# The output projection as two pairs of units with three seven-product steps, and h turned in pairs through SBUF

## The chip, the cores and the metric

The kernel runs on one core of a Trainium2 chip. The metric is the time of one execution in device microseconds (us); the median of three runs stands for a kernel. TensorE multiplies matrices, VectorE and ScalarE prepare and finish its operands, GpSimd copies small blocks, and SyncE issues the loads from HBM.

## The reference, cut to what matters

One decoder layer over 256 tokens of width 2048, in float32. The part that the change touches is the output projection, the residual and the entry of the MLP:

```python
merged = sum(sigmoid(gate_j) * (o_j @ w_branch[j]) for j in range(4))
h = x + merged @ w_out                       # 2048 x 2048
v = rms_norm(h, g_mlp)
h = h + square(relu(v @ w_up)) @ w_down      # 2048 x 8192 and 8192 x 2048
```

After it come a gated embedding (`w_pg`) and a last RMSNorm.

## The kernel before, in words

**Units and tiles.** A weight matrix is cut into units of 512 output columns; a unit takes eight tiles of 256 rows, each 128 x 1024 in SBUF. Tiles pass through a ring of four slots. For each tile SyncE loads the raw values, ScalarE rounds a high part (`split_hi`, L456), VectorE subtracts it to get the low part (`split_lo`, L463), and TensorE makes twelve products of 128x128 by 128x512: two blocks of rows, two halves of the tokens, and three products each (high by high, high by low, low by high). ScalarE and VectorE split three tiles ahead of TensorE (`AHEAD`), and ScalarE may overwrite a slot only when TensorE has used it.

**Order.** Each engine has its own instruction queue and runs it strictly in the order written out in the code; semaphores join the queues. A wait on one engine holds back all that stands behind it on that engine.

**Output projection before.** Its four units (`U_WO`) run nearly one after the other: `place` and `ENTRY` put six tiles of the first unit ahead of two of the second, then the rest. TensorE uses `products` (L480 to L482), 12 products for every tile. After each unit VectorE adds the sum in PSUM to `h` (L2058), cuts the new 512 columns of `h` into 32x32 turned blocks in PSUM (`turn_h`, `strips`, L539), ScalarE puts the blocks in place (`blocks`, L550, sixteen copies), scales and rounds them (`hidden_hi`, L520, four pieces by `g_mlp`), and VectorE makes the low part (`hidden_lo`, L530). So three of the four units of `v` are ready when the MLP begins, and the fourth is turned during the first MLP pair.

**MLP.** It runs in four rounds of four pairs (p = 0 and 1 by `w_up`, p = 2 and 3 by `w_down`). A pair takes two units together, tile by tile, in sixteen steps i = 0 to 15: row block j of unit c, in the order (0,0), (0,1), ... (5,0), (5,1), (6,0), (7,0), (6,1), (7,1). At a *short step* (j = 2 or 5, two tiles at once) TensorE makes 7 block products of three matmuls, 21, where two plain tiles take 24. For it VectorE makes four weight combinations (`t_raw`, L2150, L2153, L2154), ScalarE their high parts (L1369), VectorE their low parts (L2139), and the four sums of the token blocks are needed as well (`up_token_sums`, L2093 and L2085 to L2088; high part L1417 on ScalarE; low part L2184 on VectorE). VectorE declares the first tile of a short step split only when the combinations are made.

In the first MLP pair the only short step is j = 5 (`SHORT_FIRST`), so that its sums have ten steps in which to be made; the sums for j = 2 are first used in the next pair.

**Pairs that turn.** Pairs 1 and 2 of a round, and the last pair of all (`final`, called the final pair here), turn two units of 512 columns through SBUF: VectorE cuts strips (`unit_turn`, L2100, at steps 0 and 3), GpSimd moves the first eight blocks (L1518) and ScalarE the other eight (L1343, four at a time at steps 3, 4, 6, 7), ScalarE rounds (`unit_hi`, L1350, steps 5 and 9), VectorE makes the low part (`unit_lo`, L2111, steps 6 and 10). The final pair turns `h` for the gated embedding in this way and has short steps at j = 2 and 5, and adds its product to `h` (L2208 and, at steps 13 and 15, L2216).

Of the kernel before, what the change touches and what calls it, by code (L numbers as in the profile page):

```python
# [25 lines left out]
P = 128  # L26
# [101 lines left out]
SHORT_FIRST = (5,)  # L128


def short_steps(g, p):

    return SHORT_FIRST if p == 0 and isinstance(g, int) and g == 0 else SHORT[p]


def short_count(g, p, e, times, plus):

    if isinstance(g, int) and g == 0:
        return times * (sum(len(short_steps(0, q)) for q in range(p)) + e) + plus
    return g * (times * SHORT_ALL) + (times * (SHORT_BEFORE[p] + e - len(SHORT[0]) + len(SHORT_FIRST)) + plus)  # L140
# [4 lines left out]
LEAD, BETWEEN = TPU - 2, 2  # L145
# [8 lines left out]
ENTRY = two_units(LEAD, BETWEEN)  # L154
ENTRY_PG = two_units(TPU // 2, TPU // 2)


def place(n, j):

    return ENTRY[n * TPU + j] if n < 2 else (n, j)  # L160

# [4 lines left out]


def lag(n):

    return BETWEEN - 1 if n == 1 else 0  # L170


def hybrid_layer(nc, a, out):
    ctx = ExitStack()
    with ctx:
# [138 lines left out]
        junk = at(rd[0], [D])  # L314
# [20 lines left out]
        whole = at(t_at, [TK, S])  # L335
# [71 lines left out]
        dve = sem("dve_step")  # L407
        up_sums = sem("up_sums")
# [90 lines left out]
        def pair_tile(g, p, i):  # L499

            n, j = divmod(2 * TPU * p + i, TPU)
            return g * (2 * NCH) + (U_FF + n), j

# [132 lines left out]
        def _(sp):  # L636
# [108 lines left out]
            for n in range(NCH):  # L745
                for j in range(TPU):
                    m, kj = place(n, j)
                    load_tile(sp, U_WO + n, j, tile(a["w_out"], m * TPU + kj))
                if n == 0:

                    sp.wait_ge(sg["merged_done"], NCH)
                    sp.dma_start(h[:, :, :], a["x"].rearrange("(t p) d -> p t d", p=P)).then_inc(h_in, 16)

            def pair_loads(g, p):
                for i, (j, c) in enumerate(PAIR_ORDER):
                    n = 2 * p + c
                    src = tile(a["w_up"], g * (NCH * TPU) + (n * TPU + j)) if n < NCH else\
                        tile(a["w_down"], g * TPU + ((n - NCH) * (NFG * TPU) + j))
                    u, jj = pair_tile(g, p, i)
                    load_tile(sp, u, jj, src)  # L760

            for p in range(PAIRS):
                pair_loads(0, p)
# [26 lines left out]
        def _(pe):  # L790
# [231 lines left out]
            for n in range(NCH):  # L1022
                for j in range(TPU):
                    m, kj = place(n, j)
                    g = G_WO + m
                    if m == 0 and kj in (0, TPU - 2):
                        pe.wait_ge(tp_lo, TP_M + (NCH if kj else NCH - 1))
                    products(pe, U_WO + n, j, g, g % 2, m_hi, m_lo, kj * TK, kj == 0, kj == TPU - 1)

# [6 lines left out]
            def pair_of_units(g, p):  # L1036

                up = p < PAIRS // 2
                x_hi_, x_lo_ = (v_hi, v_lo) if up else (f_hi, f_lo)
                s_hi, s_lo = (up_high, up_low) if up else (dn_high, dn_low)  # L1040
                first_pair = p == 0 and isinstance(g, int) and g == 0
                steps = short_steps(g, p)
                if first_pair:
                    pe.wait_ge(tp_lo, TP_H + NCH - 1)
                else:
                    pe.wait_ge(temps_free, g * PAIRS + p)
                if p == 0:
                    pe.wait_ge(grp_free, g * (4 * NCH) + (2 * G_FF - 2))
                for i, (j, c) in enumerate(PAIR_ORDER):
                    u, jj = pair_tile(g, p, i)  # L1050
                    s = jj % RING
                    if p == 0 and i == 1:
                        pe.wait_ge(grp_free, g * (4 * NCH) + 2 * G_FF)
                    if p == PAIRS // 2 and i in (0, TPU, TPU + TPU // 2):
                        pe.wait_ge(tp_lo, g * NCH + (TP_FF + {0: NCH - 2, TPU: NCH - 1}.get(i, NCH)))
                    if first_pair and i == 2 * SHORT_FIRST[0]:
                        pe.wait_ge(tp_lo, TP_H + NCH)
                    half = lambda x, k, tt: x[:, 2 * j + k, tt * P:(tt + 1) * P]
                    if j in steps:
# [15 lines left out]
                        if up:  # L1075
# [21 lines left out]
            for p in range(PAIRS):  # L1097
                pair_of_units(0, p)
# [3 lines left out]
            pe.wait_ge(temps_free, NFG * PAIRS)  # L1102
# [40 lines left out]
        def _(act):  # L1143
# [173 lines left out]
            def hidden_hi(k):  # L1317
                quad_hi(act, TP_H + k, side_of(TP_H + k), v_hi[:, 4 * k:4 * k + 4, :], g_mlp[:, 4 * k:4 * k + 4])

# [7 lines left out]
            for n in range(NCH):  # L1327
                for j in range(TPU):
                    split_hi(act, U_WO + n, j + AHEAD)
                    if n == 0:  # L1330
                        turned(j - 1, TP_M + NCH - 1, (NCH - 1) % 2)
                    if n == 0 and j == 5:
                        merged_hi(NCH - 1)
                    t = j - lag(n)
                    if n:
                        turned(t, TP_H + n - 1, side_of(TP_H + n - 1))
                    if n and t == 4:
                        hidden_hi(n - 1)

# [6 lines left out]
            def unit_hi(tp, c, dst):  # L1346

                act.wait_ge(tp_in, tp + 1)
                act.wait_ge(half_in, tp + (1 - TP_FF))
                act.activation(dst.rearrange("p k t -> p (k t)"), relu[c][:, :], ACT.Copy).then_inc(tp_hi, 1)  # L1350

            def pair_of_units(g, p, final=False):

                first_pair = p == 0 and isinstance(g, int) and g == 0
                tiles = [2 * j for j in short_steps(g, p)]
                for i in range(2 * TPU):
# [30 lines left out]
                    if i == UNIT_ENDS[1] and p < 2:  # L1387
                        relu_square(0, p)
                    if p in (1, 2) or final:
                        tp = TP_P if final else g * NCH + (TP_FF + 2 * (p - 1))  # L1390
                        if i == 1 and not final:
                            relu_square(1, p - 1)
# [10 lines left out]
                        if i in (5, 9):  # L1403
                            c = int(i == 9)
                            k = 4 * (c if final else 2 * (p - 1) + c)
                            unit_hi(tp + c, c, (v_hi if final else f_hi)[:, k:k + 4, :])
# [5 lines left out]
                    if first_pair:  # L1412
                        turned(i, TP_H + NCH - 1, side_of(TP_H + NCH - 1))
                        if i in (2, 4):
                            e = int(i == 2)
                            act.wait_ge(up_sums, i // 2)
# [9 lines left out]
                        if i == 9:  # L1426
                            act.wait_ge(var_done, 2)
                            act.activation(rstd[:, 1, :], ssq[:, 1, :], ACT.Sqrt).then_inc(std_done, 1)
                        if i == 12:
                            act.wait_ge(rstd_done, 2)  # L1430

            for p in range(PAIRS):
# [68 lines left out]
        def _(gp):  # L1501
# [13 lines left out]
            for q in range((NFG + 1) * NCH):  # L1515
                gp.wait_ge(strips_done, TP_FF + q + 1)
# [8 lines left out]
        def _(v):  # L1525
# [496 lines left out]
            def hidden_lo(k):  # L2022
                quad_lo(v, TP_H + k, side_of(TP_H + k), v_lo[:, 4 * k:4 * k + 4, :], v_hi[:, 4 * k:4 * k + 4, :],
                        g_mlp[:, 4 * k:4 * k + 4])

# [25 lines left out]
            def turn_h(k, tp):  # L2051

                strips(v, side_of(tp + k), lambda tt: h[:, tt, k * C:(k + 1) * C])

            def add_residual(n, par):

                hc = h[:, :, n * C:(n + 1) * C]
                v.tensor_tensor(hc, acc[par][:, :].rearrange("p (t n) -> p t n", t=TT), hc, ALU.add)\  # L2058
                    .then_inc(grp_free, 2)

            for n in range(NCH):
                for j in range(TPU):
                    split_lo(v, U_WO + n, j + AHEAD)
                    m, kj = place(n, j)
                    if kj == TPU - 1:
# [365 lines left out]
```

## Time and profile before

| | |
|---|---|
| median of 3 runs | 1551.68 us (1551.67 to 1551.78) |
| profiled execution | 1551.78 us |
| its span in the trace | 1550.0 us (1.78 us lie outside it) |
| TensorE busy | 1541.4 us, 99% of the span, 7105 matmuls |
| VectorE busy | 1269.4 us, 82% |
| ScalarE busy | 955.1 us, 62% |
| GpSimd busy | 287.4 us, 19% |
| granted clock of TensorE | 0.999 of full speed |

The times of matmuls in the trace overlap, since they are pipelined and their ends are modelled: a matmul is listed with 0.39 us, but the next one starts long before it ends. The pace of TensorE is therefore read from start to start. For VectorE, ScalarE and GpSimd, start and duration can be taken as they stand, and a bracket behind a row gives the idle time ahead of it and who ended it.

### The profile page before, as it was taken

What the parts mean: (1) busy time and instruction counts of PE and PEld (TensorE: products, weight loads), DVE (VectorE), ACT (ScalarE), POOL (GpSimd) and SP (SyncE); (2) the same over time, 40 slices, a digit from 0 to 9 for tenths busy, and PEclk for the clock granted to TensorE, in tenths of its full rate; (3) what the DMA queues carried; (4) which work ended last, traced back from release to release, by engine and by line L of the source; (5) the groups of instructions that cost most, each with busy time, mean ns of one, the idle gap of its engine ahead of it and who ended that gap; (6) DMA issues with size and microseconds to landing.
All of it is one profiled execution on the core that took longest, in us unless ns stands there. A gap on an engine that the chain in (4) does not pass through costs nothing.

```text
span 1550.0 us, 20497 instructions
## 1 busy us (share of the span) xinstructions
PE 1541.4 (99%) x7105; PEld 1272.5 (82%) x7105; DVE 1269.4 (82%) x1554; ACT 955.1 (62%) x1308; POOL 287.4 (19%) x407
## 2 busy tenths in 40 slices
PE   9999999999999999999999999999999999999998
PEld 8888887878878888888888888888888888888887
DVE  6679988768999867996689888889879888889965
ACT  6564466655444555666778844776458755776754
POOL 0222276543000000000004200330004200423300
PEclk9999999999999999999999999999999999999999
DMA  9765567565666667876656656565655665556663
GB/s 329 265 198 192 156 206 236 191 214 177 195 215 205 190 230 278 277 248 244 200 192 195 197 193 215 190 207 189 202 204 190 204 212 187 189 195 204 229 199 127
DMA packets 93761, 324.17 MB, mean 209 GB/s; under 512 B 10864, under 2 KB 14448, under 8 KB 93296
## 3 DMA queue, kind: packets, MB, share of 16 engines
q1 hardware_dynamic: 93536, 322.88, 62.7%
q8 instruction: 44, 0.72, 0.2%
q14 instruction: 37, 0.30, 0.1%
q10 hardware_dynamic: 144, 0.26, 0.1%
HBM read 312.62 MB, written 10.49 MB: 208 GB/s over the span
## 4 chain that ended last, share of the span: by engine, by line
PE 99%; ACT 0%; ACTq 0%; issue 0%; POOL 0%; DVE 0%; POOLq 0%
PE ps L480 17%; PE ps L481 17%; PE ps L482 17%; PE ps L1033 15%; PE ps L1032 15%; PE ps L1034 15%; PE ps L811 0%; PE ps L1123 0%; PE ps L1122 0%; PE ps L1124 0%; PE ps L814 0%; PE ps L817 0%; PE ps L895 0%; PE ps L920 0%; PE ps L971 0%; PE ps L795 0%
## 5 line engine op out<-in xcount | busy, mean ns | idle before, releaser
L456 ACT ACTIVATE sb<-sb 128x1024 fp32r<-128x1024 f32 x525 | 551.8, 1058 | 465.4 <-PE ps L482 265.4
L463 DVE TENSOR_TENSOR sb<-sb,sb 128x1024 fp32r<-128x1024 f32 x498 | 609.0, 1234 | 171.9 <-ACT sb L456 163.9
L480 PE MATMUL ps<-sb,sb 128*128 128x512 f32 (+1 forms) x1152 | 448.3, 389 | 0.0
L481 PE MATMUL ps<-sb,sb 128*128 128x512 f32 (+1 forms) x1152 | 445.5, 387 | 0.0
L482 PE MATMUL ps<-sb,sb 128*128 128x512 f32 (+1 forms) x1152 | 445.4, 387 | 0.0
L1032 PE MATMUL ps<-sb,sb 128*128 128x512 f32 x997 | 387.8, 389 | 0.0
L1033 PE MATMUL ps<-sb,sb 128*128 128x512 f32 x997 | 387.8, 389 | 0.0
L1034 PE MATMUL ps<-sb,sb 128*128 128x512 f32 x997 | 387.8, 389 | 0.0
L1518 POOL COPY sb<-sb 32x256 f32<-32x256 f32 x160 | 139.7, 873 | 943.0 <-DVE sb L2100 937.0
L480 PEld LDWEIGHTS ps<-sb,sb 128*128 128x128 f32 x1152 | 216.3, 188 | 49.1 <-issue 4.2
L482 PEld LDWEIGHTS ps<-sb,sb 128*128 128x128 f32 x1152 | 216.3, 188 | 44.2
L481 PEld LDWEIGHTS ps<-sb,sb 128*128 128x128 f32 x1152 | 216.3, 188 | 43.0
L1034 PEld LDWEIGHTS ps<-sb,sb 128*128 128x128 f32 x997 | 187.2, 188 | 38.8
L1032 PEld LDWEIGHTS ps<-sb,sb 128*128 128x128 f32 x997 | 187.2, 188 | 38.8
L1033 PEld LDWEIGHTS ps<-sb,sb 128*128 128x128 f32 x997 | 187.2, 188 | 38.8
L576 POOL COPY sb<-sb 32x256 f32<-32x256 f32 (+1 forms) x112 | 76.0, 679 | 188.8 <-DVE sb L568 184.4
L596 POOL COPY sb<-sb 32x192 f32<-32x192 f32 x128 | 70.7, 552 | 49.2 <-PE ps L924 31.4
L1369 ACT ACTIVATE sb<-sb 128x1024 fp32r<-128x1024 f32 x54 | 57.4, 1062 | 21.1 <-DVEq L2155 13.9
L1343 ACT ACTIVATE sb<-sb 32x256 f32<-32x256 f32 x160 | 66.4, 415 | 4.3 <-DVE sb L2100 2.0
L2139 DVE TENSOR_TENSOR sb<-sb,sb 128x1024 fp32r<-128x1024 f32 x54 | 65.5, 1255 | 0.0
L2145 DVE TENSOR_TENSOR sb<-sb,sb 128x1024 fp32r<-128x1024 f32 x27 | 32.9, 1217 | 31.7 <-ACT sb L456 31.7
L550 ACT ACTIVATE ps<-ps 32x256 f32<-32x256 f32 x144 | 50.5, 351 | 5.5 <-DVE ps L539 3.6
(274 smaller groups left out, 1066.0 us busy)
## 6 DMA issues: line engine op xcount, KB each, us to landing
sb<-in_w_gate SPq DMA_DIRECT2D x128, 512.0 KB, 3.8
sb<-in_w_up SPq DMA_DIRECT2D x128, 512.0 KB, 3.9
sb<-in_w_down SPq DMA_DIRECT2D x128, 512.0 KB, 4.1
sb<-in_w_mix SPq DMA_DIRECT2D x56, 512.0 KB, 4.1
sb<-in_w_branch SPq DMA_DIRECT2D x32, 512.0 KB, 4.7
sb<-in_w_out SPq DMA_DIRECT2D x32, 512.0 KB, 4.2
sb<-in_w_pg SPq DMA_DIRECT2D x32, 512.0 KB, 4.3
gate_mem<-sb SPq DMA_DIRECT2D x16, 512.0 KB, 5.3
```

The lines of the kernel that those rows point to most:

```text
L456: act.activation(whi[:, j % RING, :], raw[:, j % RING, :], ACT.Copy).then_inc(hi_done, 1)
L463: eng.tensor_tensor(wlo[:, j % RING, :], raw[:, j % RING, :], whi[:, j % RING, :].bitcast(F32), ALU.subtract).then_inc(lo_done, 1)
L480: pe.matmul(o, xh, w_h, start=first and k == 0, stop=False)
L481: pe.matmul(o, xh, w_l, start=False, stop=False)
L482: mm = pe.matmul(o, xl, w_h, start=False, stop=last and k == TK - 1)
L576: ins = gp.tensor_copy(dst[32 * r:32 * r + 32, :, :, 32 * q:32 * q + 32], lane_strips(n, blocks)[32 * q:32 * q + 32, r])
L596: ins = gp.tensor_copy(dst[32 * r:32 * r + 32, :, 32 * q:32 * q + 32], src[32 * q:32 * q + 32, r])
L1032: pe.matmul(o, xh, w_h, start=start, stop=False)
L1033: pe.matmul(o, xh, w_l, start=False, stop=False)
L1034: return pe.matmul(o, xl, w_h, start=False, stop=stop)
L1343: ins = act.activation(*pair_block(c, m), ACT.Copy)
L1518: ins = gp.tensor_copy(*pair_block(q % 2, i))
```

## The change

The four units of the output projection become two pairs of units in the form of the MLP pairs, numbered p = -2 (first output pair) and p = -1 (second output pair). The first has one short step (j = 5), the second two (j = 2 and 5). The token sums of `merged` for them are made in the first output pair, in buffers of their own in the region of `o_hi` and `o_lo`. The units of `h` are no longer turned in PSUM one by one: two are turned through SBUF in the second output pair (after the first has ended) and two in the first MLP pair, by the steps of the pairs that turn, with rounding and low part scaled by `g_mlp` in four pieces. The first MLP pair has its one short step at j = 2 where it was at j = 5; its token sums for j = 2 are made at step 0 of that pair, those for j = 5 at step 8. The squares for the RMSNorm move on ScalarE from steps 5 and 6 to steps 7 and 8, and their scratch space moves to the free region.

The diff, cut to its core:

```diff
-SHORT_FIRST = (5,)
+SHORT_FIRST = (2,)
+SHORT_OUT = [(5,), (2, 5)]
+OUTS = len(SHORT_OUT)
...
-        junk = at(rd[0], [D])
+        junk = at(rb[0], [D])
```

On SyncE:

```diff
-            for n in range(NCH):
-                for j in range(TPU):
-                    m, kj = place(n, j)
-                    load_tile(sp, U_WO + n, j, tile(a["w_out"], m * TPU + kj))
-                if n == 0:
-
-                    sp.wait_ge(sg["merged_done"], NCH)
-                    sp.dma_start(h[:, :, :], a["x"].rearrange("(t p) d -> p t d", p=P)).then_inc(h_in, 16)
...
+                    if p < 0:
+                        src = tile(a["w_out"], (n + NCH) * TPU + j)
...
+                    if p == -OUTS and i == TPU - 1:
+                        sp.wait_ge(sg["merged_done"], NCH)
+                        sp.dma_start(h[:, :, :], a["x"].rearrange("(t p) d -> p t d", p=P)).then_inc(h_in, 16)
```

On TensorE:

```diff
+                x_hi_, x_lo_ = (m_hi, m_lo) if p < 0 else (v_hi, v_lo) if up else (f_hi, f_lo)
+                s_hi, s_lo = (out_high, out_low) if p < 0 else (up_high, up_low) if up else (dn_high, dn_low)
...
+                if p == -OUTS:
+                    pe.wait_ge(tp_lo, TP_M + NCH - 1)
+                    pe.wait_ge(grp_free, 2 * G_WO - 2)
...
+                    if p == -OUTS and i == 1:
+                        pe.wait_ge(grp_free, 2 * G_WO)
+                    if p == -OUTS and i == 2 * SHORT_OUT[0][0]:
+                        pe.wait_ge(tp_lo, TP_M + NCH)
...
-                    if first_pair and i == 2 * SHORT_FIRST[0]:
-                        pe.wait_ge(tp_lo, TP_H + NCH)
+                    if first_pair and i in (0, TPU, TPU + TPU // 2):
+                        pe.wait_ge(tp_lo, TP_H + {0: NCH - 2, TPU: NCH - 1}.get(i, NCH))
...
+                        if p < 0:
+                            pe.wait_ge(out_sums_lo, 1 if p == -OUTS else len(SEVEN))
```

On ScalarE:

```diff
+                if scale is not None:
+                    for k in range(4):
+                        ins = act.activation(dst[:, k, :], relu[c][:, k * S:(k + 1) * S], ACT.Copy, scale=scale[:, k:k + 1])
...
+                hidden = p == -1 or first_pair
...
-                    if p in (1, 2) or final:
+                    if p in (1, 2) or final or hidden:
...
+                    if first_pair:
+                        if i in (1, 9):
+                            e = int(i == 9)
+                            act.wait_ge(up_sums, e + 1)
                             act.activation(up_high[:, e, :, :], up_raw[:, e, :, :], ACT.Copy).then_inc(up_sums_hi, 1)
-                        if i == 4:
-                            hidden_hi(NCH - 1)
-                        if i in (5, 6):
-                            tt = i - 5
+                        if i in (7, 8):
+                            tt = i - 7
```

On GpSimd:

```diff
-            for q in range((NFG + 1) * NCH):
-                gp.wait_ge(strips_done, TP_FF + q + 1)
+            for q in range((NFG + 2) * NCH):
+                gp.wait_ge(strips_done, TP_H + q + 1)
```

On VectorE:

```diff
+                if scale is not None:
+                    for k in range(4):
+                        ins = v.scalar_tensor_tensor(out=dst[:, k, :], in0=relu[c][:, k * S:(k + 1) * S],
+                                                     scalar=scale[:, k:k + 1], in1=hi[:, k, :].bitcast(F32),
+                                                     op0=ALU.mult, op1=ALU.subtract)
...
+                            if hidden:
+                                h_turn(2 * (p + 1) + c, G_FF)
...
+                    if p == -OUTS:
                         if i == 0:
+                            v.wait_ge(sg["merged_done"], NCH)
+                            strips(v, (NCH - 1) % 2, lambda tt: merged[:, tt * C:(tt + 1) * C])
                         if i in (1, 3):
+                            v.wait_ge(tp_lo, TP_M + NCH - 1)
+                            kept_token_sums(int(i == 1), m_hi, m_lo, out_whole, out_raw).then_inc(out_sums, 1)
...
+                    if first_pair:
+                        if i in (0, 8):
+                            v.wait_ge(tp_lo, TP_H + (3 if i else 2))
+                            kept_token_sums(int(i == 8), v_hi, v_lo, whole, up_raw).then_inc(up_sums, 1)
+                        if i in (2, 10):
+                            e = int(i == 10)
+                            v.wait_ge(up_sums_hi, e + 1)
                             v.tensor_tensor(up_low[:, e, :, :], up_raw[:, e, :, :], up_high[:, e, :, :].bitcast(F32),
                                             ALU.subtract).then_inc(up_sums_lo, 1)
-                        if i == 8:
+                        if i == 10:
                             mean_square(1)
-                        if i == 11:
+                        if i == 12:
                             inverse(1)
```

`kept_token_sums` is `up_token_sums` with its source and target as arguments. Within a step VectorE's order is: split (or the work of the short step), turn or low part of a turned unit, token sums or their low part.

## Rows read from the trace of the kernel before

**Rows 1.** Page, part 1: busy time, share of the span, instructions.
```profile
PE 1541.4 (99%) x7105; PEld 1272.5 (82%) x7105; DVE 1269.4 (82%) x1554; ACT 955.1 (62%) x1308; POOL 287.4 (19%) x407
```
**Rows 2.** TensorE in order of time (start, us): first matmuls of stages.
```profile
689.34 0.50 PE L480 MATMUL ps<-sb,sb 128*128 128x512 f32 x1
...
776.55 0.39 PE L1032 MATMUL ps<-sb,sb 128*128 128x512 f32 x1
...
1412.35 0.39 PE L1032 MATMUL ps<-sb,sb 128*128 128x512 f32 x1
...
1454.51 0.39 PE L480 MATMUL ps<-sb,sb 128*128 128x512 f32 x1
```
**Rows 3.** VectorE in order of time, the last branch product.
```profile
690.33 1.22 DVE L2041 TENSOR_TENSOR sb<-ps,sb 128x1024 f32<-128x1024 f32 x1
```
**Rows 4.** VectorE in order of time, the final pair.
```profile
1413.36 1.22 DVE L2216 TENSOR_TENSOR sb<-ps,sb 128x1024 f32<-128x1024 f32 x1
...
1416.85 1.18 DVE L2145 TENSOR_TENSOR sb<-sb,sb 128x1024 fp32r<-128x1024 f32 x1
...
1420.24 0.77 DVE L2154 TENSOR_TENSOR sb<-sb,sb 128x512 f32<-128x512 f32 x1
...
1424.54 1.41 DVE L463 TENSOR_TENSOR sb<-sb,sb 128x1024 fp32r<-128x1024 f32 x1
...
1431.78 1.42 DVE L2111 TENSOR_TENSOR sb<-sb,sb 128x1024 fp32r<-128x1024 f32 x1
...
1436.86 0.69 DVE L2154 TENSOR_TENSOR sb<-sb,sb 128x512 f32<-128x512 f32 x1
...
1456.48 1.30 DVE L2100 STREAM_TRANSPOSE sb<-sb 128x512 f32<-128x512 f32 x2
1457.70 1.18 DVE L2216 TENSOR_TENSOR sb<-ps,sb 128x1024 f32<-128x1024 f32 x1
```
**Rows 5.** VectorE in order of time, the first MLP pair.
```profile
781.84 0.68 DVE L2093 TENSOR_TENSOR sb<-sb,sb 128x512 f32<-128x512 f32 x1
782.56 0.29 DVE L2085 TENSOR_TENSOR sb<-sb 128x128 f32<-128x128 f32 x1
...
783.63 1.22 DVE L463 TENSOR_TENSOR sb<-sb,sb 128x1024 fp32r<-128x1024 f32 x1
...
789.66 0.69 DVE L2184 TENSOR_TENSOR sb<-sb,sb 128x512 fp32r<-128x512 f32 x1
...
792.04 1.66 DVE L530 SCALAR_TENSOR_TENSOR sb<-ps,sb,sb 128x256 fp32r<-128x256 f32 x4 [0.56 <-ACT sb L520]
```
**Rows 6.** VectorE in order of time, the third MLP pair, GpSimd at work beside it.
```profile
877.80 0.48 DVE L2085 TENSOR_TENSOR sb<-sb 128x128 f32<-128x128 f32 x1
...
879.40 1.22 DVE L463 TENSOR_TENSOR sb<-sb,sb 128x1024 fp32r<-128x1024 f32 x1
```
**Rows 7.** GpSimd in order of time, eight block copies of one unit each.
```profile
866.00 5.26 POOL L1518 COPY sb<-sb 32x256 f32<-32x256 f32 x8 [22.94 <-DVE sb L2100]
...
1416.98 9.23 POOL L1518 COPY sb<-sb 32x256 f32<-32x256 f32 x8 [30.01 <-DVE sb L2100]
```
**Rows 8.** ScalarE in order of time, the final pair.
```profile
1422.07 1.04 ACT L456 ACTIVATE sb<-sb 128x1024 fp32r<-128x1024 f32 x1
...
1428.61 1.04 ACT L1350 ACTIVATE sb<-sb 128x1024 fp32r<-128x1024 f32 x1
...
1433.42 1.70 ACT L1343 ACTIVATE sb<-sb 32x256 f32<-32x256 f32 x4
```
**Rows 9.** ScalarE in order of time, the first MLP pair.
```profile
785.14 0.61 ACT L1417 ACTIVATE sb<-sb 128x512 fp32r<-128x512 f32 x1
...
790.44 1.57 ACT L520 ACTIVATE sb<-ps,sb 128x256 fp32r<-128x256 f32 x4
...
792.83 1.93 ACT L1424 ACTIVATE sb<-sb 128x2048 f32<-128x2048 f32 x1
...
797.57 1.06 ACT L456 ACTIVATE sb<-sb 128x1024 fp32r<-128x1024 f32 x1
```

More of the change, by code:

```diff
@@ L127 @@
 SHORT_ALL = sum(len(steps) for steps in SHORT)
-SHORT_FIRST = (5,)
+SHORT_FIRST = (2,)
+SHORT_OUT = [(5,), (2, 5)]
+OUTS = len(SHORT_OUT)
+STEPS_OUT = sum(len(steps) for steps in SHORT_OUT)
 def short_steps(g, p):
+    if p < 0:
+        return SHORT_OUT[p]
     return SHORT_FIRST if p == 0 and isinstance(g, int) and g == 0 else SHORT[p]
@@ L138, in short_count @@
     if isinstance(g, int) and g == 0:
-        return times * (sum(len(short_steps(0, q)) for q in range(p)) + e) + plus
-    return g * (times * SHORT_ALL) + (times * (SHORT_BEFORE[p] + e - len(SHORT[0]) + len(SHORT_FIRST)) + plus)
+        return times * (sum(len(short_steps(0, q)) for q in range(-OUTS, p)) + e) + plus
+    return g * (times * SHORT_ALL) + (times * (STEPS_OUT + SHORT_BEFORE[p] + e - len(SHORT[0]) + len(SHORT_FIRST)) + plus)
 PAIR_ORDER = [(j, c) for j in range(TPU - 2) for c in range(2)] + [(j, c) for c in range(2) for j in (TPU - 2, TPU - 1)]
@@ L1095, in pair_of_units @@
                     mm.then_inc(tile_used, 1)
-            for p in range(PAIRS):
+            for p in range(-OUTS, PAIRS):
                 pair_of_units(0, p)
@@ L1326, in _ @@
                         merged_hi(n - 1)
[L1327 to L1338, printed above, removed]
             def act_blocks(c, which):
@@ L1385, in relu_square @@
                         act.activation(relu[c][:, :], relu[c][:, :], ACT.Square).then_inc(sg["sq_done"], 1)
-                    if i == UNIT_ENDS[1] and p < 2:
+                    if i == UNIT_ENDS[1] and 0 <= p < 2:
                         relu_square(0, p)
-                    if p in (1, 2) or final:
-                        tp = TP_P if final else g * NCH + (TP_FF + 2 * (p - 1))
-                        if i == 1 and not final:
+                    if p in (1, 2) or final or hidden:
+                        tp = TP_H + 2 * (p + 1) if hidden else TP_P if final else g * NCH + (TP_FF + 2 * (p - 1))
+                        if i == 1 and p in (1, 2):
                             relu_square(1, p - 1)
@@ L2049, in _ @@
                 v.sem_inc(sg["merged_done"], 1)
[L2051 to L2065, printed above, removed]
-                        group_ready(v, U_WO + n, j)
-                        if m == 0:
-                            v.wait_ge(h_in, 16)
-                        add_residual(m, (G_WO + m) % 2)
-                    t = j - lag(n)
-                    if n == 0 and j == 0:
-                        v.wait_ge(sg["merged_done"], NCH)
-                        strips(v, (NCH - 1) % 2, lambda tt: merged[:, tt * C:(tt + 1) * C])
-                    if n == 0 and j == 5:
-                        merged_lo(NCH - 1)
-                    if n and t == 0:
-                        v.wait_ge(grp_free, 2 * (G_WO + n))
-                        turn_h(n - 1, TP_H)
-                    if n and t == 4:
-                        hidden_lo(n - 1)
             def token_sums(linked, s, x, k0):
@@ L2217, in pair_of_units @@
                         ins.then_inc(grp_free, 2)
-            for p in range(PAIRS):
+            for p in range(-OUTS, PAIRS):
                 pair_of_units(0, p, link)
```

140 lines of the change are left out of this document (70 added, 70 removed).

## The prediction

> **What bounds the kernel now.** I read the busy times first: TensorE works in 99% of the span, every other engine less [rows 1]. Then I took TensorE in order of time, start to start. From the first matmul of the output projection to the first of the MLP it runs 384 matmuls in 776.55 - 689.34 = 87.21 us, 0.2271 us each; the final pair, 186 matmuls, takes 1454.51 - 1412.35 = 42.16 us, 0.2267 us each [rows 2]. So the stage that the change rewrites has no hole, and a short step with all its side work runs at the same pace as plain tiles. A matmul left out is worth 0.2267 us, and only as long as VectorE and ScalarE still deliver on time. What to look for is therefore their lead. The final pair before has the form of the new pairs (two units turned through SBUF, adds to h), so I use its rows as a ruler, with T for the start of a pair on TensorE.
>
> **What it saves.** Three short steps of 21 matmuls in place of 24: 9 x 0.2267 = 2.04 us. The first MLP pair keeps one short step. Nothing else is removed from TensorE.
>
> **What it adds where nothing waits.** In the first output pair the second tile already needs the other PSUM bank, which the last branch product's multiply frees at 690.33 + 1.22 = 691.55 [rows 3]; TensorE is there at 689.34 + 12 x 0.2267 = 692.06. Half a microsecond of cover: cost 0, at most 0.2. The token sums of merged (two sets of 1.79 us [rows 5] and their roundings) go to VectorE at steps 1 to 5, for use at step 10, some 15 us later: 0. SyncE's queue keeps 32 loads of the output matrix and the load of x behind the eighth; only their order changes, and VectorE asks for x later than before: 0. ScalarE gives up four times sixteen copies in PSUM and takes eight per unit, GpSimd the other eight. In the second output pair nothing on TensorE needs the units being turned. Its danger is the second short step: in the final pair the combinations for it end at 1436.86 + 0.69 = 1437.55 [rows 4], and TensorE wants them after 117 matmuls, at 1412.35 + 26.52 = 1438.87. Of these 1.3 us the scaled forms take some 0.8: on ScalarE four pieces of 1.57 in all [rows 9] against 1.04 in one [rows 8], on VectorE 1.66 [rows 5] against 1.42 [rows 4]. So 0.5 us is left; I take 0 and keep up to 1 us for the upper end.
>
> **The first MLP pair: VectorE's wait.** Here the short step comes at j = 2, after four tiles, and its token sums are made in the same pair, behind a turn. TensorE wants the first tile of it after 48 matmuls, T + 10.88, and the sums' low part after 54, T + 12.24. VectorE's queue in order:
>
> - It enters late. At the end of the final pair its last add starts at 1457.70, and 1.22 of that is the turn of a third unit (from 1456.48), which the second output pair doesn't have [rows 4]. TensorE had gone on at 1454.51 [rows 2]: 1.97 late. The scaled forms add some 0.5 (estimate from the differences above): T + 2.5. Bounds T + 2.0 and T + 2.9.
> - Add, split of tile 3, turn, up to the split of the short tile: 1416.85 - 1413.36 = 3.49 [rows 4]: T + 6.0.
> - The token sums in between: 1.79 where GpSimd rests (781.84 to 783.63, the last four operations 1.07 of it) [rows 5]. Beside GpSimd the same four took 879.40 - 877.80 = 1.60 [rows 6], which makes 2.3. GpSimd begins its copies as the strips are cut, so I take 2.2, bounds 1.8 and 2.4: T + 8.2.
> - Split and combinations to the end of L2154: 1420.24 + 0.77 - 1416.85 = 4.16 [rows 4]: T + 12.4, where TensorE waited from T + 10.9.
> - Only behind the low parts of the combinations (1424.54 - 1416.85 = 7.69 after the short tile's split [rows 4]) does the low part of the sums come, 0.69 [rows 5]: T + 8.2 + 7.7 + 0.7 = T + 16.6. TensorE can't pass T + 12.24 without it.
>
> That is 4.4 us, the first wait included. What stands behind it on TensorE is everything.
>
> **The same pair: ScalarE's wait.** Tile 12 (j = 6) needs the fourth turned unit, at 144 - 3 = 141 matmuls, T + 31.97 if nothing had waited.
>
> - ScalarE splits tile 6 at 1422.07 - 1416.85 = 5.22 after VectorE's short tile [rows 4, 8]: T + 13.4.
> - From there to the end of its last four copies it has no pause in the final pair: 1433.42 + 1.70 - 1422.07 = 13.05 [rows 8], plus 0.53 for the scaled first unit: T + 27.0.
> - Then the squares, now at steps 7 and 8: square, split, square take 797.57 - 792.83 = 4.74 [rows 9]; the splits of tiles 12 and 13 1.06 each, between them the scaled second unit 1.57 and the sums' high part 0.61 [rows 9]: T + 36.0.
> - On VectorE the split of tile 13, 1.22, and the low part of the last unit in four pieces, 1.66 [rows 5]: T + 38.9. Neighbouring rows overlap by some 0.1; TensorE needs about as much in all to take up again. I set the two against each other and take T + 38.8.
>
> TensorE is at tile 12 38.8 - 31.97 = 6.8 us late. This holds the 4.4 of the other wait, since ScalarE's row of work doesn't depend on when TensorE moves on. The same row puts the third unit's low part at 13.4 + (1428.61 - 1422.07) + 1.57 + 1.06 + 1.22 + 1.66 = T + 25.5 [rows 5, 8, 9], and TensorE, 4.4 late, wants it after 93 matmuls, T + 25.5: no further wait to speak of. GpSimd's copies (9.23 us a unit [rows 7]) are done some 3 us before they are asked for. Behind tile 12 the root of the norm stands two steps later than before, but TensorE is now late as well, and the next pair starts with its usual lead.
>
> **A rule against it.** GpSimd's eight copies took 9.23 us beside a short step and 5.26 us beside calmer work [rows 7], and the four sum operations 1.60 against 1.07 [rows 5, 6]. The Trainium skill (SBUF - State Buffer, section "Who interferes with whom") says that a VectorE instruction with two SBUF inputs and a GpSimd instruction that reads SBUF exclude each other for a whole instruction. By that rule all five sum operations could each wait for a copy; the rows show 0.5 us for the four. The sum above goes by the rows; what the full exclusion would give is rival D.
>
> **The sum.** 6.8 - 2.04 = 4.8 us longer. Against the profiled execution's own 1551.78 us: 1556.5; it stood 0.1 above the median, so I say **1556.4**. With the lower bounds (lateness 2.0, sums 1.8, half a microsecond less for overlaps) the delay is 5.4, 1555.1; with the upper ones (2.9, 2.4, 0.5 to 1 lost in the output pairs) 8.2, 1557.8.
>
> **Rivals.**
>
> A, the forecast: both waits, chance 0.62.
>
> B: only VectorE's wait counts, because ScalarE regains 2.4 us. For it: it holds slack elsewhere, 62% busy [rows 1]. Against it: its row of 13 us without a pause comes from the trace. 4.4 - 2.04: 1554.1. Chance 0.12.
>
> C, the other side: the lead of three tiles swallows everything and the nine matmuls are pure gain: 1551.7 - 2.0 = 1549.7. It decides at one place, the sums' low part in the first MLP pair: VectorE would have to issue it by T + 12.0, 4.5 us sooner than worked out, and the turned units would have to be equally early. For it: VectorE is idle 18% of the span [rows 1]. Against it: at pair starts it has next to none of that. Chance 0.08.
>
> D: GpSimd stops VectorE at each of the five sum operations for one copy, 5.26 / 8 = 0.66 us [rows 7]: 3.3 us for the 0.4 in the sum, 2.9 more on both chains: 1559.3. Chance 0.05.
>
> E: the lateness spreads. The 0.5 us left at the second output pair's second short step is not there, or the MLP pair after the first loses its lead: 0.5 to 2.5 us more, 1557 to 1559. Chance 0.13.
>
> **How the numbers follow.** The likeliest, A, gives 1556.4, with 1555.1 to 1557.8 as its own range. 0.2%, about what a measurement of this kernel can tell from no change, is 3.1 us: slower begins at 1554.8. A, D and E lie above it, B just below, C well inside; a gain of over 3.1 us isn't in 2.04 us of matmuls. Hence slower 0.78, same 0.20, faster 0.02. The range leaves out C, D and the edges of B and E: 1553.8 to 1558.6.
>
> **What would show it.** In the profile after: TensorE's matmuls 7096; the pace 0.2267 unbroken through both output pairs; in the first MLP pair a hole of about 1.5 us ahead of the first short matmul, one of about 3 us six matmuls later that ends with VectorE's low part of the sums, and one of about 2.3 us at tile 12 that ends with the last scaled low part; in no later pair a hole. No holes there would make it C; a hole inside an output pair, E; a first MLP pair of some 45 us instead of 49.6 (42.85 + 6.8), B.

## The result, and the profile after

The changed kernel takes 1558.74 us (median of 5 runs, 1558.37 to 1560.31) against 1551.78 us (1551.67 to 1552.23): ratio 1.0046, 95% interval 1.0034 to 1.0058, 6.96 us longer. The forecast was 1556.4, with a range up to 1558.6: slower, as said, by 2.3 us more than said. Its profiled execution took 1558.74 us, 1557.0 of them in the trace.

Page, part 1, against [rows 1]:

```profile
PE 1542.0 (99%) x7096; PEld 1271.2 (82%) x7096; DVE 1299.1 (83%) x1593; ACT 954.4 (61%) x1286; POOL 314.0 (20%) x439
```

Nine matmuls are gone. TensorE in order of time (start, length), the rows that answer to [rows 2]: the first matmuls of the two output pairs and of the first MLP pair (774.52, called T again), then the places where it stopped, and the start of the next pair:

```profile
689.39 0.50 PE L1027 MATMUL ps<-sb,sb 128*128 128x512 f32 x1
...
732.36 0.39 PE L1027 MATMUL ps<-sb,sb 128*128 128x512 f32 x1
...
774.52 0.39 PE L1027 MATMUL ps<-sb,sb 128*128 128x512 f32 x1
...
785.17 0.39 PE L1029 MATMUL ps<-sb,sb 128*128 128x512 f32 x1
788.44 0.47 PE L1027 MATMUL ps<-sb,sb 128*128 128x512 f32 x1 [2.88 <-DVEq L2128]
...
792.10 0.77 PE L1027 MATMUL ps<-sb,sb 128*128 128x512 f32 x1 [1.98 <-DVE sb L2171]
...
815.33 0.50 PE L1027 MATMUL ps<-sb,sb 128*128 128x512 f32 x1 [1.08 <-DVE sb L2076]
...
826.38 0.39 PE L1027 MATMUL ps<-sb,sb 128*128 128x512 f32 x1
```

Before, the pair behind the first MLP pair began here:

```profile
819.39 0.39 PE L1032 MATMUL ps<-sb,sb 128*128 128x512 f32 x1
```

From the first output matmul to T it is 774.52 - 689.39 = 85.13 us, where it was 87.21 [rows 2], 2.08 less: the 2.04 us are saved, and no matmul of the output pairs starts late. The first MLP pair takes 826.38 - 774.52 = 51.86 us where it took 819.39 - 776.55 = 42.84, its 189 matmuls at the pace of 0.2267: 9.02 more. 9.02 - 2.08 = 6.94, the whole difference. Read from start to start, less the pace of 0.2267, its three holes are 3.04 us (ahead of the first short matmul), 2.21 (six matmuls later, ended by the sums' low part, L2171) and 1.24 (tile 12, ended by the last scaled low part, L2076). That is 6.49 of the 9.02. The rest is in the busy time by stretches (busy time and instructions of each engine, then the granted clock of TensorE, the DMA share and GB/s):

```profile
732.30:774.50 42.20, 42.20 (x187) 34.94 (x187) 38.76 (x45) 30.23 (x45) 13.98 (x16) 1.00 0.58 193
785.40:792.00 6.60, 1.83 (x7) 1.05 (x6) 6.18 (x8) 4.75 (x8) 2.12 (x3) 0.84 0.41 133
792.00:797.00 5.00, 4.90 (x12) 3.93 (x13) 4.56 (x5) 4.92 (x10) 2.55 (x3) 0.53 0.52 160
797.00:826.40 29.40, 28.32 (x125) 23.03 (x125) 22.04 (x32) 23.06 (x35) 3.40 (x6) 1.00 0.57 178
```

In the stretch behind the first two holes the granted clock is 0.53: matmuls start every 0.43 us in place of 0.2267, TensorE's lower level of 1.2 GHz. In 5.0 us at the pace of 0.2267 there would be 22 matmuls, and it makes 12: some 2.3 us lost.

VectorE in that pair, in order of time, answering to [rows 4, 5]:

```profile
777.95 1.22 DVE L2201 TENSOR_TENSOR sb<-ps,sb 128x1024 f32<-128x1024 f32 x1
...
781.44 0.65 DVE L2056 TENSOR_TENSOR sb<-sb,sb 128x512 f32<-128x512 f32 x1
...
783.72 1.45 DVE L2117 TENSOR_TENSOR sb<-sb,sb 128x1024 fp32r<-128x1024 f32 x1
...
787.38 0.77 DVE L2126 TENSOR_TENSOR sb<-sb,sb 128x512 f32<-128x512 f32 x1
...
791.27 0.68 DVE L2171 TENSOR_TENSOR sb<-sb,sb 128x512 fp32r<-128x512 f32 x1
```

Its last add (L2201) starts at T + 3.43; then the sums (L2056 and on), the split of the short tile (L2117), the end of the combinations (L2126), the sums' low part. The chain that ended last, through tile 12 (start, length, what):

```profile
791.35 0.61 DVE sb L2171
792.10 0.77 PE ps L1027
792.86 0.43 PE ps L1028
...
800.75 1.06 ACT sb L457
...
803.55 2.01 ACT sb L1422 x2
...
806.41 2.00 ACT sb L1422 x2
...
813.69 1.59 DVE sb L2076 x4
```

The chain leaves VectorE at 792.10, passes over TensorE at its low clock, and goes on over ScalarE's row of splits, copies and squares (L1422) to VectorE's last low part.

### The profile page after: what moved, and what is told of

It is laid out like the page before. It is cut to its first block, busy times and chain, and to the rows that moved or that the text cites. A ratio compares the mean times of both kernels' runs of the same rounds, so it can differ in the third digit from the quotient of the medians.

```text
span 1557.0 us, 20561 instructions
## 1 busy us (share of the span) xinstructions
PE 1542.0 (99%) x7096; PEld 1271.2 (82%) x7096; DVE 1299.1 (83%) x1593; ACT 954.4 (61%) x1286; POOL 314.0 (20%) x439
## 4 chain that ended last, share of the span: by engine, by line
PE 48%; DVE 1%; ACT 1%; issue 0%; ACTq 0%; DVEq 0%
PE ps L1027 14%; PE ps L1028 14%; PE ps L1029 14%; PE ps L482 1%; PE ps L481 1%; PE ps L483 1%; PE ps L1122 0%; PE ps L1121 0%; PE ps L1123 0%; ACT sb L1422 0%; DVE sb L464 0%; ACT sb L457 0%; DVE sb L2111 0%; DVE sb L2076 0%; ACT sb L1326 0%
## 5 line engine op out<-in xcount | busy, mean ns | idle before, releaser
L1027 PE MATMUL ps<-sb,sb 128*128 128x512 f32 x1122 | 437.9, 390 | 5.9 <-DVEq L2128 2.9
L1028 PE MATMUL ps<-sb,sb 128*128 128x512 f32 x1122 | 437.3, 390 | 0.0
L1029 PE MATMUL ps<-sb,sb 128*128 128x512 f32 x1122 | 437.2, 390 | 0.0
L481 PE MATMUL ps<-sb,sb 128*128 128x512 f32 (+1 forms) x1024 | 398.4, 389 | 0.0
L482 PE MATMUL ps<-sb,sb 128*128 128x512 f32 (+1 forms) x1024 | 395.7, 386 | 0.0
L483 PE MATMUL ps<-sb,sb 128*128 128x512 f32 (+1 forms) x1024 | 395.6, 386 | 0.0
L1516 POOL COPY sb<-sb 32x256 f32<-32x256 f32 x192 | 166.3, 866 | 923.4 <-DVE sb L2063 916.2
L1326 ACT ACTIVATE sb<-sb 32x256 f32<-32x256 f32 x192 | 79.6, 415 | 4.8 <-DVE sb L2063 2.0
L2111 DVE TENSOR_TENSOR sb<-sb,sb 128x1024 fp32r<-128x1024 f32 x60 | 73.0, 1257 | 0.0
L2117 DVE TENSOR_TENSOR sb<-sb,sb 128x1024 fp32r<-128x1024 f32 x30 | 36.9, 1229 | 27.0 <-ACT sb L457 27.0
L2122 DVE TENSOR_TENSOR sb<-sb 128x1024 f32<-128x1024 f32 x30 | 38.9, 1298 | 0.0
```

The costliest lines, as they stand in the source:

```text
L481: pe.matmul(o, xh, w_h, start=first and k == 0, stop=False)
L482: pe.matmul(o, xh, w_l, start=False, stop=False)
L483: mm = pe.matmul(o, xl, w_h, start=False, stop=last and k == TK - 1)
L1027: pe.matmul(o, xh, w_h, start=start, stop=False)
L1028: pe.matmul(o, xh, w_l, start=False, stop=False)
L1029: return pe.matmul(o, xl, w_h, start=False, stop=stop)
```

## The experiments

**Theory I, the row of work:** the end of the first MLP pair is set by one row of VectorE's and ScalarE's instructions. Holes and the low clock lie inside the time that this row takes; to close one of them moves the wait to the next. **Theory II, the sum of holes:** each hole, and the low clock behind it, is a loss of its own. All runs below were timed beside the kernel before, whose medians were 1551.73 to 1551.83; the change has its 1558.74 from a set of its own, beside 1551.78. Time is the median; a difference of 1 to 2 us is not much more than what the runs of one of these kernels differ by, so verdicts rest on the traces too.

| edit | median (range), us | ratio, 95% interval |
|---|---|---|
| holes filled | 1559.8 (1557.77 to 1560.28) | 1.0048, 1.0035 to 1.0062 |
| sums' low part first | 1558.18 (1557.81 to 1558.65) | 1.004, 1.0027 to 1.0054 |
| squares later | 1556.61 (1556.08 to 1558.23) | 1.0032, 1.002 to 1.0044 |
| no short step in the MLP pair | 1555.7 (1553.99 to 1556.33) | 1.002, 1.0011 to 1.0029 |
| both of these | 1552.16 (1551.71 to 1552.72) | 1.0003, 0.9994 to 1.0012 |
| no short step, sums later | 1551.83 (1551.62 to 1552.56) | 1.0001, 0.9992 to 1.001 |
| no short step, sums and squares later | 1550.38 (1550.08 to 1550.76) | 0.9991, 0.9982 to 1.0 |
| one short step in the second output pair | 1556.66 (1556.28 to 1557.49) | 1.0032, 1.002 to 1.0044 |
| copies wait for the sums | 1558.09 (1557.32 to 1558.26) | 1.0038, 1.0024 to 1.0052 |
| no scaling by g_mlp | 1555.6 (1554.55 to 1555.92) | 1.0023, 1.0013 to 1.0032 |

**Holes filled.** TensorE multiplies into an idle bank while it would wait:

```diff
+                        def fill(n):
+                            for _ in range(n if first_pair else 0):
+                                pe.matmul(temp_bank(p, 2), v_hi[:, 0, 0:P], ..., start=True, stop=True)
+                        fill(11)
                         pe.wait_ge(lo_done, u * TPU + (jj + 1))
...
+                        fill(8)
                         pe.wait_ge(lo_done, u * TPU + (jj + 2))
```

> Two theories. Row of work: the end of the first MLP pair is set by one row of VectorE and ScalarE work (entry, turn, sums, short step, copies, scaled parts); holes on TensorE ahead of it and the slow stretch of its clock lie inside that row and cost little by themselves. Sum of holes: each hole and the slow stretch is a loss of its own. Here 11 and 8 idle products into a PSUM bank that is cleared afterwards fill most of the two holes at the short step, so that TensorE keeps working; nothing is left out. Both expect the granted clock at 1.00 throughout the pair. Row of work: 0.7 us less than the changed kernel (ScalarE's wait for a tile that the slow TensorE released late), 1558.0, with a longer hole at tile 8 or 12. Sum of holes: the slow stretch is given back, 2.2 us less, 1556.5.

TensorE in order of time, and the stretch behind the holes:

```profile
785.09 2.65 PE L1069 MATMUL ps<-sb 128*128 128x512 f32 x11
788.03 0.50 PE L1027 MATMUL ps<-sb,sb 128*128 128x512 f32 x1 [0.29 <-DVEq L2136]
...
789.52 1.97 PE L1069 MATMUL ps<-sb 128*128 128x512 f32 x8
791.77 0.47 PE L1027 MATMUL ps<-sb,sb 128*128 128x512 f32 x1 [0.28 <-DVE sb L2179]
```
```profile
792.00:797.00 5.00, 5.00 (x23) 4.09 (x23) 4.38 (x5) 4.92 (x10) 2.88 (x3) 1.00 0.50 146
```

The clock stays at 1.00, and TensorE then waits 0.68 us at tile 8 and 1.94 at tile 12, where the change had no wait and one of 1.24. The profiled execution took 1557.77 us, 0.97 less than the change's. Theory II asked for 1556.5, theory I for 1558.0. So in this execution the 2.3 us of low clock were for the most part time that TensorE would have waited in any case: theory I. The median of 1559.8 bears out neither: three of the five executions took 1559.8 to 1560.28 us, at a mean granted clock of 0.997, and only the other two 1557.77 and 1558.08, at 0.998 and 0.999. What made the three longer left no trace; a clock that falls behind the hole at tile 12 would do it (as in the run without short step, below), but that isn't shown. Over five runs this kernel and the change can't be told apart.

**The sums' low part first,** ahead of the combinations' low parts on VectorE:

```diff
+                    if first_pair and i == 2:
+                        up_sums_low(0)
...
-                        if i in (2, 10):
-                            e = int(i == 10)
```

> VectorE makes the low part of the token sums ahead of the low parts of the combinations in step 2 of the first MLP pair. The second hole (2.2 us) should shrink to some 0.4 us, and the clock should not fall. Row of work: the row is as long as before, so a new hole of nearly 3 us opens at tile 8 and the end gains 0.7 us: 1558.0. Sum of holes: 1.8 us of the hole and 2.2 us of the slow stretch come back: 1554.7.

TensorE's waits (line waited for: us in total, times, longest):

```profile
PE ps L1027 <- DVE sb L2082: 4.2, 2, 2.4
PE ps L1027 <- DVEq L2136: 2.9, 1, 2.9
```

The second hole shrinks from 2.21 to 0.30 us. What was closed there stands again at tile 8 (2.57, start to start) and tile 12 (1.93), both ended by scaled low parts (L2082), and the time is the change's. Theory II fails here.

**No short step in the first MLP pair; squares later; token sums later.** Three edits to the row itself. The four runs without the short step are a square of the other two:

```diff
-SHORT_FIRST = (2,)
+SHORT_FIRST = ()
...
-                        if i in (7, 8):
-                            tt = i - 7
+                        if i in (10, 11):
+                            tt = i - 10
...
-                        if i in (0, 8):
-                            v.wait_ge(tp_lo, TP_H + (3 if i else 2))
+                        if i in (8, 11):
+                            v.wait_ge(tp_lo, TP_H + (3 if i == 11 else 2))
```

(Squares later also moves the mean, root and reciprocal to steps 13 and 14; sums later moves their rounding to steps 9 and 12 and their low parts to 10 and 13; without the short step its combinations go, and so do the copy and the four adds at step 12 that belong to it.)

Squares later, with the short step kept:

> The two squares for the norm go from ScalarE's steps 7 and 8 to steps 10 and 11 of the first MLP pair, behind the last scaled unit (mean and inverse move along). Row of work and sum of holes both expect the hole of 1.24 us at tile 12 to close: 1557.4. If GpSimd's copies, not the squares, are what the last unit waits for, nothing changes: 1558.7.

No short step:

> The first MLP pair has no short step at all (three more matmuls, 0.68 us); the output pairs keep their three. Both theories expect no hole at the short step and a clock of 1.00. Row of work: the turned units are still late, holes of about 1.5 us at tile 8 and 2.2 us at tile 12: 1551.8 - 1.4 + 3.7 = 1554.1. Sum of holes: only the hole of 1.24 us at tile 12 stays: 1551.7.

Both:

> Both earlier edits at once: no short step in the first MLP pair and the squares at steps 10 and 11. Theory I (VectorE's and ScalarE's row of work sets the end of that pair): the third unit's low part was ready at 797.63 without the short step, with the squares still behind it, so the wait of 1.45 us at tile 8 stays; the wait at tile 12 (2.06 us and 1.4 us of slow clock behind it) had the squares in its row and goes. Against the kernel before: -2.04 + 0.68 + 1.45 = 0.1 us more, 1551.9. Rival (the clock falls after any hole of this size and costs its 1.4 us again): 1553.3.

No short step, sums later:

> No short step in the first MLP pair and the token sums at steps 8 and 11, but the squares left at steps 7 and 8 as in the change. With the three runs that have gone before it fills the square of two edits (sums early or late, squares early or late). Theory I: the third unit comes in time, and the squares (some 3.8 us of ScalarE ahead of the splits of tiles 12 and 13, against 2.8 us that ScalarE stood idle there or that the earlier row gives back) put the last low part some 1.5 us behind what TensorE wants at tile 12: -2.04 + 0.68 + 1.5 = 0.1 more than before, 1551.9, and up to 1.4 us above that if the clock falls behind the hole. Rival (with the sums out of the way the squares fit in as well): 1550.4.

All three:

> As the run without short step and with late squares, and the two sets of token sums of the first MLP pair at steps 8 and 11 in place of 0 and 8 (their rounding at 9 and 12, their low parts at 10 and 13). Theory I: VectorE's 2.28 us of sums and 0.89 us of low part leave the head of its queue, and ScalarE no longer stands idle for 5.3 us behind the rounding of the sums, so the turned third unit comes some 3 us or more earlier than the 797.63 of the run without short step, against the 1.45 us that TensorE waited. No hole is left: -2.04 + 0.68 = -1.36, 1550.4, below the kernel before. Rival (GpSimd's copies and the scaled pieces set the third unit, not the sums): the wait of 1.45 us stays, 1551.9.

TensorE's waits, first without the short step, then also with later squares, then with later sums instead:

```profile
PE ps L1027 <- DVE sb L2079: 3.2, 2, 1.9
```
```profile
PE ps L1027 <- DVE sb L2079: 1.3, 1, 1.3
```
```profile
PE ps L1027 <- DVE sb L2079: 1.1, 1, 1.1
```

With squares later alone the wait at tile 12 is gone and 0.68 us at tile 8 stays; the kernel is 2.1 us better than the change, where 1.3 were expected; the rest was not traced down. Without the short step two waits stay, at tile 8 (third unit, 1.45) and tile 12 (fourth, 2.06). Later squares take away the one at tile 12 and leave 1.50 at tile 8, later sums the one at tile 8 and leave 1.30 at tile 12. With both edits the answer on waits for that pair has no line left, and TensorE is busy all through (first two stretches of the pair):

```profile
774.60:788.00 13.40, 13.40 (x61) 11.09 (x60) 12.97 (x13) 8.04 (x12) 6.09 (x7) 1.00 0.64 208
788.00:792.00 4.00, 4.00 (x19) 3.34 (x18) 1.37 (x2) 3.96 (x8) 3.73 (x7) 1.00 0.71 261
```

Against the kernel before in the same sets the four stand at +3.9, +0.3, +0.1 and -1.4 us; expected were +2.3, +0.1, +0.1 and -1.4. Only the first is far off. In its trace the clock fell behind the hole at tile 12, which I hadn't counted:

```profile
812.00:815.00 3.00, 3.00 (x9) 2.32 (x8) 1.80 (x3) 0.56 (x1) 0.00 (x0) 0.50 0.48 152
```

Nine matmuls took 3.65 us there in place of 2.04 (9 x 0.2267), 1.6 lost. Its eleven executions lie in two groups: five of 1553.99 to 1554.36 us (mean granted clock 0.998 or 0.999) and six of 1555.70 to 1556.33 (0.997, one of them 0.998). The traced one, 1555.76, is of the second; without the 1.6 us it would be at 1554.2, where theory I had 1554.1. That the clock held in the first group fits, but no trace of it is kept. Behind the last wait of the row nothing hides a low clock: there it costs its full length, and theory I holds only for what lies ahead of that wait.

The last is all the gain there was to have, six matmuls of 0.2267 = 1.36 us. It is faster than both kernels (no run of it as long as the shortest of the kernel before), by less than the 0.2% that I called measurable.

**Where the lateness comes from.** One short step in the second output pair in place of two:

```diff
-SHORT_OUT = [(5,), (2, 5)]
+SHORT_OUT = [(5,), (5,)]
```

> The second output pair with one short step (j = 5) in place of two, nothing else changed. It tells where VectorE's lateness of 3.43 us at the start of the first MLP pair comes from. Theory I with the lateness from the two short steps of that pair: VectorE's last add ends its wait about 1.5 us earlier against TensorE, the whole row with it, three matmuls more (0.68 us): 1557.8. Rival (the lateness comes from the turns and scaled pieces alone, so the row stands where it stood): only the 0.68 us are added, 1559.4.

And the changed kernel without the scaled pieces (the multiplication by `g_mlp` is left out):

```diff
-                                unit_hi(tp + c, c, v_hi[:, k:k + 4, :], g_mlp[:, k:k + 4])
+                                unit_hi(tp + c, c, v_hi[:, k:k + 4, :])
```

> The changed kernel without the scaling by g_mlp: the four turned units are rounded in one instruction of 1.04 us in place of four pieces, and their low parts likewise; the multiplication by g_mlp is left out. It prices the scaled pieces, of which the prediction counted some 0.5 us into VectorE's lateness and 0.5 us more on ScalarE's row. Theory I: without them the lateness falls from 3.43 to the 1.97 us that the final pair before had, ScalarE's row loses twice 0.65 us and VectorE's last low part 0.45; tile 12 comes some 3.2 us earlier and nothing on TensorE waits longer elsewhere: 1555.5. Rival (the pieces lie in slack, the lateness is the turn's and the adds' own): 1558.7.

VectorE's split of the short tile at j = 5 and its last add with one short step, then its last add without scaling:

```profile
752.57 1.22 DVE L2117 TENSOR_TENSOR sb<-sb,sb 128x1024 fp32r<-128x1024 f32 x1
...
776.30 1.22 DVE L2201 TENSOR_TENSOR sb<-ps,sb 128x1024 f32<-128x1024 f32 x1
```
```profile
776.50 1.22 DVE L2201 TENSOR_TENSOR sb<-ps,sb 128x1024 f32<-128x1024 f32 x1
```

T is 774.94 in the one and 774.78 in the other (their 48th matmul starts at 785.59 and 785.43, less 47 x 0.2267). The lateness is 1.36 us with one short step and 1.72 without scaled pieces, against 3.43. Without either of the two, half of it or more is gone. With one short step VectorE needs 776.30 - 752.57 = 23.73 us from the split at j = 5 to its last add, in the change 777.95 - 754.22 = 23.73 as well: the 2.07 us of difference arise ahead of that split, in the stretch that begins with the first short step. Less lateness came with less time, by 2.1 us (0.9 were expected, the three matmuls more included) and 3.1 us (3.2 expected). With one short step the lateness fell by 2.07 where I had taken 1.5, and ScalarE's wait of 0.67 us behind the low clock (below) wasn't there: tile 12 starts 2.6 us sooner after T, of which the three matmuls, ahead of T, take 0.68 back. Without scaling the wait at tile 12 is gone altogether, and the two holes ahead are 1.33 and 2.21 us.

**GpSimd beside the sums.** The third unit's copies wait for them:

```diff
                 gp.wait_ge(strips_done, TP_H + q + 1)
+                if q == 2:
+                    gp.wait_ge(up_sums, 1)
```

> The changed kernel, with GpSimd's copies of the third unit held until the first token sums of the first MLP pair are done. It takes the overlap of copies and sums away and measures what it costs. By the rows: the sums shrink from 2.28 us to 1.8 us and the whole row behind them comes 0.5 us earlier, 1558.2; the copies end at some 789.3, still ahead of ScalarE's rounding of the unit at 795.7. If a copy shut VectorE out for its whole length (the rival with the highest price), the five sum operations would gain more than 2 us; if the copies only move their cost to the short tile's split and combinations, the time stays at 1558.7.

VectorE in order of time:

```profile
781.42 0.65 DVE L2058 TENSOR_TENSOR sb<-sb,sb 128x512 f32<-128x512 f32 x1
782.10 0.29 DVE L2050 TENSOR_TENSOR sb<-sb 128x128 f32<-128x128 f32 x1
...
783.16 1.22 DVE L2119 TENSOR_TENSOR sb<-sb,sb 128x1024 fp32r<-128x1024 f32 x1
...
788.21 2.75 DVE L2113 TENSOR_TENSOR sb<-sb,sb 128x1024 fp32r<-128x1024 f32 x2
790.88 0.88 DVE L2173 TENSOR_TENSOR sb<-sb,sb 128x512 fp32r<-128x512 f32 x1
```

The four small sum operations take 783.16 - 782.10 = 1.06 us where they took 1.60 in the change, the split behind them 1.22 where it took 1.45. The copies then meet the low parts: 2.75 for 2.35, 0.88 for 0.68. The first hole is 0.9 us shorter, the second 0.6 longer, and GpSimd's eight copies take 8.65 us where they took 6.03. The median is 0.65 us less than the change's, near the 0.5 expected, but the intervals overlap. Here the overlap cost the five sum operations together 0.54 us and the split 0.23, near the 0.4 of the sum and far from rival D's 3.3. The Trainium skill (SBUF - State Buffer, section "Who interferes with whom") calls the ports that the two engines share an exclusive lock, for which a VectorE instruction with two SBUF inputs contends with a GpSimd instruction that reads SBUF. The trace agrees that they cost each other time; a wait for a whole copy at each operation, as rival D read it, it doesn't show.

## Why the prediction was right in kind and 2.3 us short

**The saving and the output pairs** were right: 7096 matmuls, the pace unbroken. The danger there was the second short step of the second output pair, where I left 0.5 us; the combinations ended at 758.13 and TensorE wanted them at 732.36 + 26.52 = 758.88, 0.75 to spare. No later pair has a hole, so rival E, the lateness that spreads, did not come.

**That the holes are one delay and not a sum** was right. Rival B took away ScalarE's part, rival C all of it; the filled holes (in the traced execution) and the moved low part show that the row decides. The holes came where the text put them and were ended by what it named. The first was 3.04 us for 1.5 and the second 2.21 for 3, since lateness, sums, combinations (4.43 for 4.16) and TensorE's restart all fell on the first. The third was 1.24 for 2.3: TensorE came to it later, by the 2.3 us of low clock.

**The row to tile 12, step by step,** from T on:

| step | predicted, us | measured, us |
|---|---|---|
| lateness, start of the last add | 2.5 | 3.43 |
| add, split, turn | 3.49 | 3.49 |
| token sums | 2.2 | 2.28 |
| short tile's split to ScalarE's split of tile 6 | 5.22 | 5.48 |
| to the end of ScalarE's last copies | 13.58 | 14.33 |
| to the end of the last low part | 11.8 | 11.75 |
| tile 12 ready | T + 38.8 | T + 40.76 |

**The step that failed** is "It enters late": "the scaled forms add some 0.5", T + 2.5 with T + 2.9 as upper bound; it was T + 3.43. The ruler, 1.97, held: without scaled pieces it is 1.72. But I had priced the pieces of the first scaled unit alone (0.8 us by the second short step), let some of that be made up, and left out those of the second unit behind it. VectorE in the second output pair of the change:

```profile
736.43 1.34 DVE L2117 TENSOR_TENSOR sb<-sb,sb 128x1024 fp32r<-128x1024 f32 x1 [0.19 <-ACT sb L457]
...
752.35 1.95 DVE L2076 SCALAR_TENSOR_TENSOR sb<-sb,sb,sb 128x256 fp32r<-128x256 f32 x4
754.22 1.22 DVE L2117 TENSOR_TENSOR sb<-sb,sb 128x1024 fp32r<-128x1024 f32 x1
...
757.44 0.69 DVE L2126 TENSOR_TENSOR sb<-sb,sb 128x512 f32<-128x512 f32 x1
...
762.82 1.23 DVE L464 TENSOR_TENSOR sb<-sb,sb 128x1024 fp32r<-128x1024 f32 x1 [0.34 <-ACT sb L457]
763.96 1.67 DVE L2076 SCALAR_TENSOR_TENSOR sb<-sb,sb,sb 128x256 fp32r<-128x256 f32 x4
765.55 2.35 DVE L464 TENSOR_TENSOR sb<-sb,sb 128x1024 fp32r<-128x1024 f32 x2
```

And the final pair before, where the low parts are not scaled (L2111):

```profile
1433.43 1.23 DVE L2145 TENSOR_TENSOR sb<-sb,sb 128x1024 fp32r<-128x1024 f32 x1 [0.23 <-ACT sb L456]
...
1442.95 1.22 DVE L2111 TENSOR_TENSOR sb<-sb,sb 128x1024 fp32r<-128x1024 f32 x1
1444.08 2.35 DVE L463 TENSOR_TENSOR sb<-sb,sb 128x1024 fp32r<-128x1024 f32 x2
```

The first scaled low part starts 752.35 - 736.43 = 15.92 us after the short tile's split, for 14.93 in the final pair before [rows 4]: 0.99, most of it because ScalarE's scaled unit comes ahead of a split that VectorE waits for (1.24 us there, for 0.58). From its start to the next instruction it is 754.22 - 752.35 = 1.87 us for 1.65, 0.22 more; for the second low part 1.59 for 1.13, 0.46 more. Another 0.22 lies between the two (763.96 - 754.22 = 9.74 for 9.52), where VectorE waits for a split behind ScalarE's second scaled unit. That is 1.89. The row had started 0.43 us earlier against TensorE (736.43 - 732.36 = 4.07 for 4.50), and the other 1.46 = 3.43 - 1.97 arrive at T: nothing was made up on the way.

**A term that was missing** is the low clock. Here it costs the end only what ScalarE waits for TensorE to free a slot: the 0.67 us of idle time ahead of its split at 800.75, most of the 0.75 by which the fifth line of the table is longer than predicted. In the two traces in which the clock held with the short step kept (holes filled, and the sums' low part first) that idle time isn't there. No rival had it. 0.93 of lateness, 0.08 of sums, 0.26 and 0.75 make the 2.0 us by which tile 12 is later than predicted; the last 0.2 of the 9.02 - 6.8 = 2.2 lie in the first matmuls behind the hole there, which start more slowly.

**"No further wait to speak of" at tile 8** was right for this trace alone: there the low clock filled the time. With the clock kept up the wait was 0.68 us, the same lateness again.

**The range** was worked out from a lateness of at most 2.9 us and a clock that holds, and its top of 1558.6 falls 0.14 short of the median. One slip had no effect: rival B's 4.4 us would make the first MLP pair 42.85 + 4.4 = 47.3 us, not some 45.

## What to carry to other kernels

Where short and long work is reordered across a stage's border, work out how late each feeding engine crosses it, and add its dearer instructions in full unless a pause in that engine's row can be named that takes them up. Several holes in the bounding engine can be one delay seen at several places: find the row behind the last of them and shorten that, by moving what nobody needs soon (sums, squares) behind what is waited for. A saving of 2 us in matmuls is worth having only with that done: here the way to it was one short step fewer and two moves.

## What the runs showed of the hardware

The granted clock was 0.53 from 792 to 797, behind holes of 3.04 and 2.21 us with six matmuls between them, and 1.00 in the traced execution with 19 filler matmuls in them. It had fallen by the end of the six matmuls, ahead of the second hole:

```profile
789.00:790.00 1.00, 1.00 (x5) 0.55 (x3) 1.00 (x2) 1.00 (x2) 0.00 (x0) 0.92 0.74 106
790.00:791.00 1.00, 0.11 (x1) 0.00 (x0) 1.00 (x2) 0.96 (x3) 0.00 (x0) 0.50 0.93 365
```

The Trainium skill (TensorE: Matmul & The Clock Gate, section "HAM oscillation - how this bites in real kernels") tells of such falls behind waits; the traces agree in kind. But it was no sure thing: in the run with the sums' low part first the clock stayed at 1.00 behind a hole of 3.08 us, followed by 0.30, and it fell behind the last hole, 2.06 us, of the run without short step. What decides between these was not settled.

Keeping GpSimd away from VectorE's sums did not take their mutual cost away: of the 0.54 + 0.23 us that VectorE saved at the sums and the split, 0.40 + 0.20 came back at its next low parts.
